# Layers written out, the norm of x run per tile across the layer seam, modulation rows broadcast by the matmul engine

**Trace summary.** The page is one execution under the profiler, slowest core; times in us unless marked ns, Lnnn a source line. Parts: engine busy times, 40 slices in busy tenths (PEclk is TensorE's granted clock), DMA queues, the critical chain, the costliest instruction groups (busy, mean ns, idle before and its releaser), DMA issues.

```text
span 2119.5 us, 30573 instructions
## 1 busy us (share of the span) xinstructions
PE 1878.0 (89%) x12492; PEld 1564.1 (74%) x12492; DVE 805.8 (38%) x1450; ACT 589.2 (28%) x933; POOL 167.7 (8%) x192
## 2 busy tenths in 40 slices
PE   3799898999999997999917998989999999979992
PEld 1698555679999974888717985557799998748881
DVE  1421565762323444111163226477533234441113
ACT  1321251653122220111143203516422123201113
POOL 0201510000000000101021033100000000001001
PEclk8799999999999998999958999999999999989996
DMA  9413251312113528999682133021112224489995
GB/s 351 142 63 83 110 182 52 115 55 79 62 60 100 189 78 306 354 359 355 245 302 99 33 82 142 28 92 61 60 61 66 94 80 179 158 297 356 359 338 208
DMA packets 197424, 340.94 MB, mean 161 GB/s; under 512 B 9948, under 2 KB 121964, under 8 KB 196972
## 3 DMA queue, kind: packets, MB, share of 16 engines
q1 hardware_dynamic: 170844, 277.69, 37.8%
q10 hardware_dynamic: 18688, 33.29, 4.6%
q0 software_dynamic: 7776, 28.32, 3.8%
HBM read 309.50 MB, written 41.30 MB: 166 GB/s over the span
## 4 chain that ended last, share of the span: by engine, by line
PE 78%; DVE 9%; DMA 5%; ACT 3%; issue 3%; SPq 1%; ACTq 1%; POOL 1%; POOLq 0%; DVEq 0%
PE pair L1656 69%; PE opair L1656 5%; PE pair L1702 3%; DVE mid L1212 1%; DMA r<-mod_rows 1%; DMA hT<-in_w_mod 1%; DVE r L1497 1%; ACT r L993 1%; DMA ring<-in_w_up 1%; DVE mid L1224 1%; DMA ring<-in_w_mod 1%; ACT ysT_r L767 1%; ACTq L760 0%; DMA r<-h_rows,ids 0%; DVE mid L1253 0%
## 5 line engine op out<-in xcount | busy, mean ns | idle before, releaser
L1656 PEld LDWEIGHTS pair<-r,ring 128*128 128x128 f32 x2176 | 251.5, 194 | 21.9 <-issue 20.1
L1656 PE MATMUL pair<-r,ring 128*128 128x128 f32 x2176 | 252.0, 277 | 5.8 <-DMA ring<-in_w_up 4.5
L1656 PE MATMUL pair<-hT_r,mid_r 128*128 128x320 f32 x768 | 237.3, 309 | 0.0
L1702 PE MATMUL pair<-cst,mid 128*128 128x128 f32 x748 | 119.3, 300 | 110.8 <-DVE mid L1104 77.9
L1656 PE MATMUL pair<-r_r,ring_r 128*128 128x320 f32 x832 | 211.8, 309 | 2.2 <-DVE ring_r L1085 2.2
L1702 PEld LDWEIGHTS pair<-cst,mid 128*128 128x128 f32 x748 | 92.2, 152 | 156.0 <-DVE mid L1104 81.9
L1656 PE MATMUL pair<-ysT_r,mid_r 128*128 128x256 f32 (+1 forms) x768 | 170.3, 313 | 17.3 <-issue 17.3
L1656 PE MATMUL pair<-mid_r 128*128 128x320 f32 x576 | 178.9, 311 | 1.6 <-issue 1.6
L1656 PE MATMUL pair<-r_r,mid_r 128*128 128x256 f32 (+2 forms) x576 | 179.1, 311 | 0.0
L1656 PE MATMUL pair<-mid_r,ring_r 128*128 128x320 f32 x576 | 178.0, 309 | 0.0
L1656 PEld LDWEIGHTS pair<-r_r,ring_r 128*128 128x128 f32 x832 | 145.7, 188 | 2.7 <-DVE ring_r L1085 2.7
(11 more groups left out here) (255 smaller groups left out, 3159.6 us busy)
## 6 DMA issues: line engine op xcount, KB each, us to landing
ring<-in_w_mod SPq DMA_DIRECT2D x27, 2048.0 KB, 9.3
ring<-in_w_gate SPq DMA_DIRECT2D x34, 1024.0 KB, 7.8
ring<-in_w_up SPq DMA_DIRECT2D x34, 1024.0 KB, 12.5
ring<-in_w_down SPq DMA_DIRECT2D x34, 1024.0 KB, 11.2
ring<-in_w_in SPq DMA_DIRECT2D x24, 1024.0 KB, 7.0
expert_out<-r ACTq DMA_DIRECT2D x34, 512.0 KB, 7.4
ring<-in_w_in SPq DMA_DIRECT2D x8, 2048.0 KB, 13.3
ring<-in_w_branch SPq DMA_DIRECT2D x12, 1024.0 KB, 5.1
```

The costliest lines, as they stand in the source:

```text
L1656: return nc.tensor.matmul(out, lhsT, rhs, start=first, stop=last, skip_group_check=True)
L1702: last = nc.tensor.transpose(ps[0:s.shape[1], a:a + P], s, ident)
```

**Starting point.**

| what | before |
|---|---|
| time, median of 3 runs | 2119.63 us (2117.76 to 2123.45) |
| profiled execution: its time / its span | 2121.37 us / 2119.5 us |
| PE busy | 1878.0 us (89%) |
| DVE busy | 805.8 us (38%) |
| ACT busy | 589.2 us (28%) |
| POOL busy | 167.7 us (8%) |
| chain that ended last: PE / DVE / DMA / ACT | 78% / 9% / 5% / 3% |
| HBM read | 309.50 MB |

**Task.**

```python
for l in range(DEPTH):                      # DEPTH = 2; likewise for the latent tokens xs with c
    sh1, sc1, gt1, sh2, sc2, gt2 = modulation(c_ctx, w_mod[l], b_mod[l])   # silu(c) @ w_mod + b_mod
    h = rmsnorm(xp, g_pre_mix[l]) * (1.0 + sc1) + sh1
    y = mixer(h, w_in[l], ...)              # pooling, neighbourhood attention, latent attention, gates
    xp = xp + gt1 * rmsnorm(y, g_post_mix[l])
    h = rmsnorm(xp, g_pre_ffn[l]) * (1.0 + sc2) + sh2
    y = hier_moe(h, ...)                    # each token: 2 of 16 SwiGLU experts, weighted
    xp = xp + gt2 * rmsnorm(y, g_post_ffn[l])
```

**Patch.** The loop over layers is written out, each layer with its own list of jobs and its own set of the semaphores that cross the seam. The second layer has only its own 8 modulation products; the four for a layer ahead are not computed there. The four rows of the first norm no longer pass through DRAM: they lie in a tile `rows` on two partitions, and PE broadcasts the scale rows into PSUM with a selector as weights, and adds the shift rows in PSUM under the transposes of the scaled tiles. The norm of x for the next layer runs tile by tile behind the expert mixing of the layer before (`token_root`, `token_rows_scaled`, `tokens_evicted`), and the clearing of the semaphores comes later, inside the next layer. Weights of the next layer's first three chunks are loaded ahead of that clearing. Roots are taken by ACT with scale and bias in the activation, without the DVE instruction ahead of it. The weighting of the first picked expert row moves from ACT to DVE. In the prologue the two scale products come first, x is loaded tile by tile between the weights, and small transfers move from ACT's queue to SP's.

```diff
 MODS = [(j, 0) for j in range(4, NMOD)] + [(j, 1) for j in range(4)]
+N_OWN = NMOD - 4
+PRO = (2, 3, 0, 1)
...
+def mods_of(L):
+    return NMOD if L + 1 < DEPTH else N_OWN
+def tail_of(L):
+    return [step for step in TAIL if step[0] != "mod" or step[1] < mods_of(L)]
...
-                sp.dma_start(pro_w[i], w_mod[0, :, i * 512:(i + 1) * 512].rearrange("(k p) n -> p k n", p=P)).then_inc(pro_in[i], 16)
-            for j in range(MT):
-                for a in range(2):
-                    sp.dma_start(pro_aux[32 * j:32 * j + 2, :, a * MW:(a + 1) * MW],
-                                 mod_aux[0, 0:4, :, a * 512 + j * MW:a * 512 + (j + 1) * MW].rearrange("b r n -> r b n"))\
-                        .then_inc(pro_aux_in, 16)
-            sp.dma_start(xt, x0.rearrange("(t p) d -> p t d", p=P)).then_inc(x_loaded, 16)
-            sp.dma_start(x_res, x0).then_inc(x_stored, 16)
-            sp.wait_ge(pro_rows, 4 * MT)
-            for j in range(MT):
-                sp.dma_start(mod_rows[:, 0:4 * 512].rearrange("r (b j n) -> r b j n", b=4, j=MT)[:, :, j, :],
-                             pro_st[32 * j:32 * j + 2]).then_inc(pro_stored, 16)
-            def load_rows(signal):
-                for g in range(2):
-                    for i, c0 in enumerate((D, 0)):
-                        sp.dma_start(bc1[g][:, i, :], mod_rows[g:g + 1, c0:c0 + D].partition_broadcast(P)).then_inc(signal, 16)
-            sp.wait_ge(pro_stored, 16 * MT)
-            load_rows(pro_bc_in)
-            with sp.Fori(0, DEPTH) as L:
...
+                if i == 2:
+                    for j2 in range(MT):
+                        for a in range(2):
+                            sp.dma_start(pro_aux[32 * j2:32 * j2 + 2, :, a * MW:(a + 1) * MW],
+                                         mod_aux[0, 0:4, :, a * 512 + j2 * MW:a * 512 + (j2 + 1) * MW].rearrange("b r n -> r b n"))\
+                                .then_inc(pro_aux_in, 16)
+                    for t in range(TT):
+                        sp.dma_start(xt[:, t, :], x0[t * P:(t + 1) * P, :]).then_inc(x_loaded[t], 16)
+                sp.dma_start(pro_w[i], w_mod[0, :, j * 512:(j + 1) * 512].rearrange("(k p) n -> p k n", p=P)).then_inc(pro_in[i], 16)
+            def store_x():
...
+                    sp.dma_start(cols[:, 2 * KD:2 * KD + NM], pool_scale[ds(L, 1)].rearrange("a p n -> p (a n)")).then_inc(now[0].small_in, 16)
+                    sp.dma_start(lown[:, 0:QT], q_norm[ds(L, 1)].rearrange("a p n -> p (a n)")).then_inc(now[0].small_in, 16)
+                    sp.dma_start(lown[:, QT:QT + KVT], kv_norm[ds(L, 1)].rearrange("a p n -> p (a n)")).then_inc(now[0].small_in, 16)
+                    sp.dma_start(view(wpool_sb, 0, NM * P, g=NM), w_pool[ds(L, 1)].rearrange("a g c d -> c (a g) d")).then_inc(now[0].small_in, 16)
+                    sp.dma_start(view(router_sb, 0, KD * LG, k=KD), w_router[ds(L, 1)].rearrange("a (k p) n -> p (a k) n", p=P)).then_inc(now[0].small_in, 16)
+                    sp.dma_start(nv[:, KT - 1, :], v_cache[ds(L, 1)].rearrange("a p n -> p (a n)")).then_inc(now[0].caches_in, 16)
...
+                    for i, (key, _, _, _) in enumerate(now[0].chunks[:3]):
+                        sp.wait_ge(pro_filled, i + 1)
+                        load_chunk(key)
+                    load_small()
+                    load_key_cache()
+                else:
+                    load_chunk(now[0].chunks[0][0])
+                    sp.wait_ge(picked[TT - 1], 32)
+                    for key, _, _, _ in now[0].chunks[1:3]:
+                        sp.wait_ge(experts_done, 1)
+                        load_chunk(key)
+                    store_x()
+                    load_small()
+                    load_key_cache()
+                    sp.wait_ge(layer_done, 4)
+                    sp.sem_clear(range(sems[0].num, sems[-1].num + 1))
+                    sp.sem_clear(layer_done)
+                    for e in ("pe", "act", "dve", "pool"):
+                        sp.sem_inc(go[e], 1)
+                for key, _, _, _ in now[0].chunks[3:]:
+                    for before, release in now[0].released[key]:
                         if release[0] == "parts":
-                            sp.wait_ge(parts_ready, release[1] + 1)
...
-                await_job(sp, ("mod", NMOD - 2))
+                await_job(sp, ("mod", N_OWN - 1 if last_layer(L) else NMOD - 2))
...
-                for n in (NMOD - 2, NMOD - 1):
-                    await_mod_stored(sp, n)
-                sp.wait_ge(picked[TT - 1], 32)
-                load_rows(bc_in)
...
+            def token_root(t):
+                nc.scalar.activation(squares, xt[:, t, :], ACT.Square, accum_out=ssx[:, t:t + 1]).then_inc(now[0].x_squared, 1)
+                act.wait_ge(now[0].x_squared, t + 1)
+                nc.scalar.activation(rsx[:, t:t + 1], ssx[:, t:t + 1], ACT.Sqrt, scale=1.0 / D, bias=eps).then_inc(now[0].x_root, 1)
+            def tokens_evicted(t):
+                ps = await_job(act, ("xt", t))
+                if t == 0:
+                    ins = nc.scalar.copy(h_high[:, 0, :], ps[:, :])
+                else:
+                    for out, part in zip(grid_rows(h_high, t), token_rows(ps[:, :].rearrange("p (k n) -> p k n", k=KD))):
+                        ins = nc.scalar.copy(out, part)
+                ins.then_inc(now[0].h_high_ready, 1)
+                nc.scalar.copy(h_t[:, :, t * P:(t + 1) * P], ps[:, :].rearrange("p (k c) -> p k c", k=KD))\
+                    .then_inc(now[0].freed[now[0].pair_of[("xt", t)]], 1)
...
-                def first_gated(t):
-                    act.wait_ge(picked[t], 32)
-                    nc.scalar.mul(picks[t][:, 0, :], picks[t][:, 0, :], gate1[:, t, :]).then_inc(gated, 1)
...
+                if not last_layer(L):
+                    now[0] = layers[L + 1]
+                    split_high(0)
...
                 for t in range(TT):
-                    if t + 1 < TT:
-                        first_gated(t + 1)
                     act.wait_ge(mixed, t + 1)
-                    nc.scalar.activation((hT, ysT)[t % 2][:, 4 * D:5 * D], picks[t][:, 0, :], ACT.Square,
-                                         accum_out=ss[:, t:t + 1]).then_inc(sq3, 1)
-                    root(t, 2 * TT + t + 1)
-                    if t >= 2:
-                        act.wait_ge(added, t - 1)
-                        token_squares(t - 2)
-                act.wait_ge(added, TT - 1)
...
+                    if not last_layer(L):
+                        if t >= 1:
+                            act.wait_ge(added, t)
+                            token_root(t - 1)
+                        if t >= 2:
+                            tokens_evicted(t - 2)
+                if not last_layer(L):
+                    act.wait_ge(x2_new, TT + 1)
+                    token_root(TT - 1)
+                    act.wait_ge(root3, 3 * TT)
+                    act.sem_inc(layer_done, 1)
+                    tokens_evicted(TT - 2)
+                    tokens_evicted(TT - 1)
...
                 dve.wait_ge(pro_step, MT * (i + 1))
                 for j in range(MT):
                     own = slice(32 * j, 32 * j + 2)
-                    V.tensor_tensor(pro_st[own, i, :], pro_st[own, i, :], pro_aux[own, i, MW:2 * MW], ALU.mult).then_inc(pro_rows, 1)
-            dve.wait_ge(x_squared, TT)
...
-            with dve.Fori(0, DEPTH) as L:
+                    V.tensor_tensor(rows[0:2, b, j * MW:(j + 1) * MW], pro_st[own, b, :], pro_aux[own, b, MW:2 * MW], ALU.mult)\
+                        .then_inc(pro_rows, 1)
+            def token_rows_scaled(t):
+                dve.wait_ge(now[0].x_root, t + 1)
+                V.reciprocal(rstdx[:, t:t + 1], rsx[:, t:t + 1]).then_inc(now[0].unit_ready, 1)
+                dve.wait_ge(now[0].unit_ready, t + 1)
+                if t == 0:
+                    dve.wait_ge(now[0].scale_ready, 1)
+                if t >= 2:
+                    await_job(dve, ("xt", t - 2))
+                V.scalar_tensor_tensor(out=hb[:, t % 2, :], in0=xt[:, t, :], scalar=rstdx[:, t:t + 1],
+                                       in1=(opair if t else pair[2])[:, :], op0=ALU.mult, op1=ALU.mult).then_inc(now[0].h_ready, 1)
...
-                for t in range(TT):
-                    rows = bc1[min(t, 1)]
-                    if t >= 2:
-                        await_job(dve, ("xt", t - 2))
-                    link(V.scalar_tensor_tensor(out=hb[:, t % 2, :], in0=xt[:, t, :], scalar=rstd[:, t:t + 1],
-                                                in1=rows[:, 0, :], op0=ALU.mult, op1=ALU.mult))
-                    V.tensor_tensor(hb[:, t % 2, :], hb[:, t % 2, :], rows[:, 1, :], ALU.add).then_inc(h_ready, 1)
-                dve.wait_ge(x_stored, L * (16 * TT) + 16)
...
-                def inverse_root(t, count):
-                    dve.wait_ge(sq3, count)
-                    V.tensor_scalar(rs[:, t:t + 1], ss[:, t:t + 1], 1.0 / D, EPS, ALU.mult, ALU.add).then_inc(ms3, 1)
```

(118 more changed lines are left out.)

427 lines of the change are left out of this document (213 added, 214 removed).

**Estimate beforehand.** PE was taken as the bound in the layers, its products unchanged, with gains where it starves: prologue 12, seam 14, second layer's routing 8, roots 2, last norm about 0. Sum minus 36 us, giving 2084 us, range 2072 to 2098.

**Effect.** About level: a run takes 0.47% less time than it did.

The changed kernel took 2109.87 us (median of 8 runs, 2106.22 to 2114.04) against 2120.04 us of the kernel before, measured beside it (8 runs). The ratio is 0.9953, with a 95% interval of 0.9941 to 0.9964: about 10 us faster, where 36 were forecast. The profiled execution has a span of 2110.1 us, against 2119.5.

The account below looks back on a forecast made before the run.

Parts of the forecast that it names:

- Prologue: Start to first split product: last modulation product near 40, ACT's first copy near 45, chain behind unchanged; minus 12 us.
- the chain behind it (19.4 us) stays: Prologue: the time from ACT's first copy to PE's first split product remains 19.4 us.
- Seam: Between the layers: last scaled tile near 1101 us, split products start near 1111 instead of 1125.41; minus 14 us.
- strongest way to miss: Seam: DVE and ACT wait on each other tile by tile; with code-fetch stalls from written-out code, together 2128 us.
- The other half of that way: Code written out twice stalls the engines as it is fetched; with DVE and ACT waiting on each other, 2128 us.
- Routing of the second layer: Layer two: token list and expert weights no longer wait behind next-layer modulation products, so both come earlier; minus 8 us.
- Last norm: After the second layer's experts: gains DVE's weighting but loses the detour before each root; about 0.
- Roots: Output projection: nearly 0.2 us saved on each root; minus 2 us.

**Why the prediction was wrong.**

**The cause.** The change adds the shift rows of the first norm by matmul, as 16 fp32 records over two partitions for each tile of 128 tokens, and turns the transposes into ordinary fp32 products, 16 records instead of 8. The forecast was 2084 us, 26 less than the 2109.87 that were measured. With the row products alone left out (and with them the shift itself), the kernel took 2093.41 us: 16.5 us of the missing 26. With the transposes also back in the transposing mode it took 2088.92 us. That is what was forecast, to 5 us: PE's added work ate most of what the rows kept on chip and the overlap at the seam had won. By stages, some 15 us are missing in the prologue, 7 at the seam, 4 in the second layer's routing and 1.5 in the roots.

**Prologue: forecast minus 12 us, measured plus 2.7.** The first half was right. The last modulation product was to end near 40 us and ACT's first copy to begin near 45; they did so at 38.8 and 45.34. The step that failed is "the chain behind it (19.4 us) stays", the chain from ACT's first copy to the first split product. The prediction counted the row products and transpose of the first tile only, as latency, and took ACT for the pace of the other four. But each tile needs them: at the granted clock of 0.50 PE spends 3.7 us on row products and 3.7 us on transposes, against ACT's 3.1 us, and the chain became 33.7 us. Without row products it was 19.4 again (45.30 to 64.65 us); the forecast was 64. A product's cost should have been taken from a row: before, the prologue's modulation products (128x256, 0.11 us each at the full clock, 0.17 mixed) show that such records are not free, and the transposes (0.25 us each at the lower clock, 0.13 at the higher) were the nearest rows for what joins them. A row product, two records, took 0.46 and 0.25 us at these clocks.

The Trainium skill, "TensorE: Matmul & The Clock Gate", Terms, puts the transposing mode at 4 times the speed for fp32. Here the trace gives 2: 8 records in 1.97 us against 16 in 3.78 at the lower clock.

**Seam: forecast minus 14 us, measured minus 7.2.** The overlap works: the rows' broadcast from DRAM (14.7 us on the chain before) and the restart after the clearing are gone. The forecast had the last scaled tile near 1101 us; it came at 1106.9, as DVE waited 3.5 us for a root of ACT, which stood behind an eviction that waited for PE, and then ran beside POOL's subtractions. With every eviction taken one iteration later, the last scaled tile was there at 1102.1, and the seam still took 63.7 us, as PE was busy with its tiles until 1115.0, its last 80 records at the lower clock. Without the row products the seam took 56.7 us, and 54.7 with the transposing mode too; 55.4 was forecast. The same term was mis-sized, then, and the overlap of DVE and ACT, which the prediction had named as its strongest way to miss, was not what failed. The other half of that way, engines that stall while code is fetched, shows nowhere: the page lists 1.38 MB of instruction transfers against 1.39 before, and the long middle stages stayed within 1.8 us. A smaller loss at the seam's start is read from the trace and was not tested: the weight split that was moved ahead runs on DVE from 1061.02 to 1063.31, POOL's issue of the first gather lasts 2.99 us instead of 0.94 beside it, and the gathered rows are there that much later. That is 2.1 of the 2.6 us by which the mixing starts later; the rest lies ahead of the issue. The split moved ahead saves about 2.3 us at the seam's end (the length of one split), so it is about even.

The Trainium skill, "SBUF — State Buffer", SBUF: two separate sides, says that DVE and GpSimd share a port pair under an exclusive lock: whichever starts first holds it for the whole instruction and the other blocks, with a DVE operation that has two SBUF inputs only against a GpSimd operation that reads SBUF. The split has two SBUF inputs and started first, and the gather reads its row numbers from SBUF. Worked out by that rule, as an estimate, the issue would wait for the split's end at 1063.31 and then take its own 0.94 us, to 1064.25; the trace, at 1064.12, agrees to 0.1 us.

**Routing of the second layer: forecast minus 8 us, measured minus 4.25.** The direction was right and the size was not: the wait behind the modulation products was taken for longer than it was. PE could begin the list products only 3.5 us earlier, counted from the first output product (95.5 us against 99.0), as they then waited for DVE. And the list itself came only 2.4 us earlier (100.0 us against 102.5), since PE, idle for 9 us where modulation products had been, ran the 20 list products at the lower clock in 4.47 us instead of 2.41. With the modulation products put back, the list products took 2.41 us again and the kernel 2114.16 us. Then the first gather of rows, now issued behind 3 MB of expert weights that no longer wait, landed in 7.4 us instead of 6.1, and the end waits for the rows instead of the weights.

**Last norm: forecast 0, measured plus 0.06.** Right in the sum: DVE's weighting costs 0.75 us a tile, and the steps removed must have given about as much back; their share was not tested.

**Roots: forecast minus 2 us, measured about minus 0.5.** The time from one output tile to the next fell from 14.33 us to 14.27, and there are eight such steps, which gives 0.5 us. The DVE step that vanished took 0.15 us and a hand-over, but the root with scale and bias takes ACT 0.29 us where the plain one took 0.20.

**What to carry to other kernels.**

Moving a broadcast or an add onto an idle matmul engine is not free because the engine is idle: count its records per tile, as many as the dtype needs, price them at the lower clock unless a row shows the higher, and compare that with the engine that paces the pipeline. When a step is priced, price it for every tile, not for the first. And when an engine is relieved of work just ahead of a latency-bound stretch, look at what that work did for its clock.

**What the runs showed of the hardware.**

- TensorE's granted clock fell and stayed low while it was busy. In the changed kernel's prologue PE had records without a gap from 44 to 64 us, row products over two partitions and transposes in turns of 16 records, and was granted 0.50 (1.2 GHz) throughout; the same transposes without the row products ran at 1.00 (2.4 GHz) from 40 to 52 us. The eight records with 512 columns that broadcast the scale rows had 0.50 as well in 24 to 28 us, behind modulation products at 1.00 and a gap of 1.9 us. The Trainium skill, "TensorE: Matmul & The Clock Gate", Part 1, says that a hardware monitor sets the gate by how busy the array has been. Read as occupancy by instructions, that would have kept 1.00 here, and PE's 31.0 us near 18 (an estimate: the 160 records at the pace of the run without row products); the trace shows 0.50. Row products alone do not settle it either: the clock was back at 1.00 from 68 to 72 us among the same records, and it stood at 0.50 from 44 to 48 us, with PE busy throughout, in the run that had transposing-mode transposes and no row products. What lowers the clock was not isolated.
- Products in the transposing mode in turns with ordinary fp32 products took 0.40 us each at the lower clock; back to back they took 0.25.
- Beside a two-input pass of DVE, POOL's issue of an indirect transfer took 2.99 us instead of 0.94, and 2.93 to 3.01 us in the five other kernels that have the split in this place.
